# Seven-product blocks in a second FFN, an earlier copy of the first product, and two projections of head 1 moved

**Trace summary.** One profiled execution on the slowest core, in us unless ns is written; L12 is line 12 of the kernel. 1 busy time (PEld: TensorE's weight loads), 2 busy tenths in 40 slices (PEclk: granted clock), 3 DMA queues, 4 the chain that ended last, 5 costly groups with the idle time before them and its releaser, 6 DMA issues.

```text
span 2632.6 us, 40621 instructions
## 1 busy us (share of the span) xinstructions
PE 2517.7 (96%) x14679; PEld 2222.9 (84%) x14679; DVE 1600.8 (61%) x2500; ACT 876.1 (33%) x1358; POOL 441.2 (17%) x524
## 2 busy tenths in 40 slices
PE   6999999999899999999999999999799988999999
PEld 5888888888788888888788989898789986788887
DVE  6788766224678857882583746574777775433332
ACT  1333223222533322331241423233455553322221
POOL 2022112001211211220100000001478751000000
PEclk6899999999899999999999999999899999899999
DMA  6355433221054544542121212122111101233232
GB/s 219 108 148 164 138 120 112 63 66 54 17 153 140 168 122 132 148 141 66 32 64 57 79 55 73 48 80 64 48 41 32 48 19 56 69 97 103 88 105 87
DMA packets 363899, 238.73 MB, mean 91 GB/s; under 512 B 7633, under 2 KB 362546, under 8 KB 363826
## 3 DMA queue, kind: packets, MB, share of 16 engines
q1 hardware_dynamic: 361984, 237.01, 30.8%
q10 hardware_dynamic: 1842, 0.77, 0.2%
HBM read 235.65 MB, written 2.10 MB: 90 GB/s over the span
## 4 chain that ended last, share of the span: by engine, by line
PE 83%; DVE 8%; issue 3%; ACT 3%; POOL 1%; DMA 1%; DVEq 0%; ACTq 0%; SPq 0%; POOLq 0%
PE pu L1212 61%; PE pu L1360 6%; PE pv L1495 5%; PE pu L1220 3%; DVE h_lo L2050 1%; PE pu L1532 1%; DVE xn L2042 1%; PE pu L1513 1%; PE pv L1523 1%; POOL sqa L632 1%; PE pv L1288 1%; DVE w_lo L1791 1%; DVE w_raw L1778 1%; DVE prod L1827 1%; PE pu L1619 1%
## 5 line engine op out<-in xcount | busy, mean ns | idle before, releaser
L1212 PE MATMUL pu<-h_hi,w_hi 128*128 128x512 f32 x1776 | 506.9, 350 | 2.1 <-DVE w_lo L1739 1.8
L1212 PE MATMUL pu<-h_hi,w_lo 128*128 128x512 f32 x1776 | 505.7, 349 | 0.0
L1212 PE MATMUL pu<-h_lo,w_hi 128*128 128x512 f32 x1776 | 505.3, 349 | 0.0
L1739 DVE TENSOR_TENSOR w_lo<-w_raw,w_hi 128x1024 fp32r<-128x1024 f32 (+3 forms) x228 | 310.5, 1362 | 241.6 <-ACT w_hi L755 234.3
L755 ACT ACTIVATE w_hi<-w_raw 128x1024 fp32r<-128x1024 f32 (+3 forms) x228 | 247.8, 1088 | 579.6 <-PE pu L1212 516.3
L1756 DVE SCALAR_TENSOR_TENSOR ada_acc<-ada_raw,cs,ada_acc 128x384 f32<-128x384 f32 x588 | 337.2, 615 | 10.8 <-DVE ada_acc L1756 1.8
L1212 PEld LDWEIGHTS pu<-h_hi,w_hi 128*128 128x128 f32 x1776 | 284.5, 188 | 49.4 <-DVE w_lo L1739 2.2
L1212 PEld LDWEIGHTS pu<-h_hi,w_lo 128*128 128x128 f32 x1776 | 284.9, 188 | 45.4
L1212 PEld LDWEIGHTS pu<-h_lo,w_hi 128*128 128x128 f32 x1776 | 283.6, 188 | 44.7
L1965 DVE SCALAR_TENSOR_TENSOR xT<-pu,gate,xT 128x512 f32 (+3 forms) x136 | 81.3, 633 | 338.7 <-PE pu L1212 335.7
L684 POOL TENSOR_TENSOR ada_acc<-ada_acc,ada_parts 128x768 f32<-128x768 f32 x84 | 142.4, 1696 | 709.3 <-ACT ada_parts L762 668.9
(11 more groups left out here) (266 smaller groups left out, 4552.5 us busy)
## 6 DMA issues: line engine op xcount, KB each, us to landing
w_raw<-in_ffn_w_in SPq DMA_DIRECT2D x138, 512.0 KB, 3.8
ada_raw<-in_ada_w SPq DMA_DIRECT2D x84, 768.0 KB, 4.6
w_raw<-in_ffn_w_out SPq DMA_DIRECT2D x48, 704.0 KB, 4.4
w_raw<-in_ffn_w_in SPq DMA_DIRECT2D x76, 256.0 KB, 3.0
w_raw<-in_diff_w_qkv SPq DMA_DIRECT2D x24, 512.0 KB, 5.3
first_h<-in_ada_w SPq DMA_DIRECT2D x4, 1536.0 KB, 19.1
w_raw<-in_ffn_w_out SPq DMA_DIRECT2D x16, 384.0 KB, 3.1
w_raw<-in_ffn_w_out SPq DMA_DIRECT2D x16, 320.0 KB, 3.0
```

The lines of the kernel that those rows point to most:

```text
L1212: last = pe.matmul(banks(ch, s_), w[:, j, :], r[:, SEG[s_]], start=(j == 0 and i == 0), stop=(j == k - 1 and i == 2))
L1739: dve.tensor_tensor(w_lo[:, ch, 0:k * P], w_raw[:, ch, 0:k * P], w_hi[:, ch, 0:k * P].bitcast(F32), ALU.subtract).then_inc(split_ready[ch], 1)
```

**Starting point.**

| what | value |
|---|---|
| median of 3 runs | 2634.98 us (2632.17 to 2635.6) |
| profiled execution | 2634.54 us, span 2632.6 us, granted clock 0.971 |
| TensorE matmuls busy | 2517.7 us (96%) |
| VectorE / ScalarE / GpSimd busy | 1600.8 / 876.1 / 441.2 us |
| DMA | 238.73 MB, mean 91 GB/s |
| chain that ended last | PE 83%, DVE 8%, issue 3%, ACT 3% |

**Task.**

```python
def swiglu(h, w_in, w_out):              # w_in 1024 x 5632, w_out 2816 x 1024, float32
    gate, up = jnp.split(h @ w_in, 2, axis=-1)
    return (jax.nn.silu(gate) * up) @ w_out

def ffn_half_step(xs, md, k, g, w_in, w_out):
    h = modulate(xs, g, md[3 * k], md[3 * k + 1])
    return xs + 0.5 * md[3 * k + 2] * swiglu(h, w_in, w_out)

    # diff_project, the attention mixer's q, k and v:
    qkv = (h @ w_qkv).reshape(b, n, 3, DIFF_HEADS, 2, DIFF_DH)
    q = rms_norm(qkv[:, :, 0], qk_g[0])
    k = rms_norm(qkv[:, :, 1], qk_g[1])
```

**Patch.** A class `Blocks` carries what was written out for the third FFN, and the same functions now also run the fourth, with halves of 256 tokens and buffers of its own: 3 whole pairs, 19 block pairs, four parts in place of two. In each block pair (both FFNs) ScalarE's order differs: the first product is held before P4's weight copy and before the copy of the second half, and the copy `block_act_hi` of the first half moves from the end of a pair into the next. VectorE's `block_act_lo` of that half moves likewise. The 768-token sums' S4 is split inside the first pair, and the first `w_out` unit waits for C12, not C21. In the attention, tiles 0 and 1 of head 1 are projected before the q and k of head 0 are transposed.

```diff
-PAIRS = PAIR_FFN[3] + FFN_PAIRS
+PAIRS = PAIR_FFN[3] + BLK_PAIRS
...
+        B2 = Blocks(2, 3, b_hi, b_lo, (wx_hi, wx_lo), t_last, p_held, u_held,
...
+        B3 = Blocks(3, 5, c_hi, c_lo, (wx_hi3, wx_lo3), t_last3, p_held3, u_held3,
...
-            load_ffn(3)
+            load_block(B3)
...
-            def block_pair_act(g, f, first, nxt):
-
-                block_w_hi(g, P3, 0 if first else None)
+            def block_pair_act(B, g, f, first, nxt, sums=False):
+
                 if not first:
-                    block_silu(g - 1, 1)
-                block_w_hi(g, P4, 0 if first else None)
+                    block_act_hi(B, g - 1, f - 1, 0)
+                block_w_hi(B, g, P3, 0 if first else None)
                 if not first:
-                    block_act_hi(g - 1, f - 1, 1)
-                block_hold(g, 0, pu[:, 0], P1)
+                    block_silu(B, g - 1, 1)
+                block_hold(B, g, 0, pu[:, 0], P1)
+                if sums:
+                    act.wait_ge(blk_sum, 16)
+                    act.activation(B.s_hi[S4], B.s4_whole[:], ACT.Copy).then_inc(blk_shi, 1)
+                block_w_hi(B, g, P4, 0 if first else None)
+                if not first:
+                    block_act_hi(B, g - 1, f - 1, 1)
...
-                block_act_hi(g, f, 0)
...
+                if isinstance(h, int) and h == 0 and t >= QT:
+                    return
+                square_act(h, t)
...
+                    if isinstance(h, int) and h == 0:
+                        for t in range(QT, TT):
+                            square_act(0, t)
...
-            ffn_act(3, None)
+            block_act(B3)
...
+                    pe.wait_ge(blk_sil, 2 * (g0 + n) - 1)
+                    pe.wait_ge(blk_u, 5 * (g0 + n - 1) + C12 + 1)
+                    out_unit(0, 0)
+                    pe.wait_ge(blk_u, 5 * (g0 + n - 1) + C21 + 1)
+                    out_unit(1, 0)
...
-            def attn_pe(h, do_b, do_a, do_c):
+            def attn_pe(h, do_b, do_a, do_c, ahead=0):
...
-                    if do_a:
+                    if do_a and s >= ahead:
                         project(h, s)
...
             project_first()
             pe.wait_ge(qkv_out, TT)
+            project(1, 0)
+            project(1, 1)
             turn_qk(0)
-            attn_pe(1, True, True, False)
+            attn_pe(1, True, True, False, 2)
...
-            ffn_pe(3)
+            block_pe(B3)
...
-            def block_pair_dve(g, f, count, first, nxt):
+            def block_pair_dve(B, g, f, count, first, nxt, sums=False):
 
                 if not first:
-                    block_c21(g - 1)
-                block_t(g, T4)
-                block_w_lo(g, P3)
+                    block_c21(B, g - 1)
+                    block_act_lo(B, g - 1, f - 1, count - 1, 0)
+                block_t(B, g, T4)
+                block_w_lo(B, g, P3)
...
-                block_prod(g, 0)
-                block_act_lo(g, f, count, 0)
+                block_u(B, g, prod[:, B.halves[0]], P3, pu[:, 2], B.u_held[:, 0], U2)
+                block_prod(B, g, 0)
...
                         norm_rope(dve, rope_link, s - 2)
+                        if s < 4:
+                            head_w_lo(1, s - 2)
...
-            ffn_dve(3, None)
+            block_dve(B3)
```

More of the change, by code:

```diff
@@ L178, in build @@
         sums.close()
+        blk3 = ExitStack()
+        c_hi = sb("c_hi", [P, KP, NL], F32R, blk3)
+        c_lo = sb("c_lo", [P, KP, NL], F32R, blk3)
+        s_lat = sb("s_lat", [P, 4, HK, NL // 2], F32R, blk3)
+        p_held3 = sb("p_held3", [P, 2, NL // 2], F32, blk3)
+        u_held3 = sb("u_held3", [P, 2, NL // 2], F32, blk3)
+        t_last3 = sb("t_last3", [P, Q], F32, blk3)
+        wx_hi3 = sb("wx_hi3", [P, Q], F32R, blk3)
+        wx_lo3 = sb("wx_lo3", [P, Q], F32R, blk3)
+        sum_f323 = sb("sum_f323", [P, 4, 2, NL // 2], F32, blk3)
+        blk3.close()
         setup = ExitStack()
@@ L492, in build, with __init__, sums_at, parts @@
-        raw_of = {P1: 0, P2: 1, P3: 3}
-        sum_of = {P6: T2, P5: T1, P7: T3, P4: T4}
         def w_slot(t, x, p):
             return x[:] if p == P4 else t[:].rearrange("p a b -> p (a b)")[:, p * Q:(p + 1) * Q]
[L499 to L503, removed]
+        class Blocks:
+            def __init__(self, k, norm, hi, lo, wx, t_last_, p_held_, u_held_, s_hi, s_lo, temps, s4_whole, before):
+                self.k, self.norm, self.n, self.hn = k, norm, FFN_N[k], FFN_N[k] // 2
+                self.halves = (slice(0, self.hn), slice(self.hn, self.n))
+                self.hi, self.lo, self.wx, self.p_held, self.u_held = hi, lo, wx, p_held_, u_held_
+                self.s_hi, self.s_lo, self.temps, self.s4_whole = s_hi, s_lo, temps, s4_whole
+                self.g0, (self.sums0, self.shi0) = (k - BLK) * BLK_COUNT, before
+                self.t_buf = (w_raw[:, 0, 2 * Q:3 * Q], w_raw[:, 1, 2 * Q:3 * Q], t_last_[:], w_raw[:, 1, 2 * Q:3 * Q])
+                self.w_source = {P1: raw_quarter(GATE, 0), P6: self.t_buf[T2], P2: raw_quarter(GATE, 1), P5: self.t_buf[T1],
+                                 P7: self.t_buf[T3], P3: raw_quarter(UP, 1), P4: self.t_buf[T4]}
+                self.pair = PAIR_FFN[k]
+            def sums_at(self, i, jj):
+                return self.s4_whole[:, 2 * jj:2 * jj + 2, :] if i == S4 and self.s4_whole is not None else self.temps[:, i]
+            def parts(self):
+                return [(f0, kp, whole, self.g0 + g) for f0, kp, whole, g in BLK_PARTS]
@@ L576, in quarters @@
                                      wi[:, b * HK:(b + 1) * HK, ch * FC + f, :]).then_inc(blk_in[2 * ch + b], 16)
-                pair = PAIR_FFN[BLK]
+                pair = B.pair
                 for f in range(BLK_WHOLE):
@@ L581, in load_block @@
                     pair += 1
-                for f0, kp, whole, g0 in BLK_PARTS:
+                for f0, kp, whole, g0 in B.parts():
                     n = kp - whole
@@ L944, in block_pair_act, with block_sums_hi @@
                     split_hi(1, *nxt)
-                block_act_hi(g, f, 0)
[L947 to L955, removed]
+            def block_sums_hi(B, jj):
+                for n, i in enumerate((S1, S3, S2) if B.s4_whole is not None else (S1, S3, S2, S4)):
+                    act.wait_ge(blk_sum, B.sums0 + 8 * jj + 5 + n)
+                    act.activation(B.s_hi[i][:, 2 * jj:2 * jj + 2], B.sums_at(i, jj), ACT.Copy).then_inc(blk_shi, 1)
@@ L956, in block_act @@
+            def block_act(B):
+                b = B.pair
                 for f in range(BLK_WHOLE):
                     if f:
[L958 to L963, removed]
+                        block_sums_hi(B, f - 1)
+                    ahead = (lambda ch: block_ahead_hi(B, B.g0, b + BLK_WHOLE, ch)) if f == BLK_WHOLE - 1 else None
+                    silu_pair(b + f, f, B.n, DC, B.k, f, (False, False), f == 0, ahead)
@@ L964, in block_act @@
                 pair = b + BLK_WHOLE
-                for f0, kp, whole, g0 in BLK_PARTS:
+                for f0, kp, whole, g0 in B.parts():
                     n = kp - whole
-                    block_pair_act(g0, whole, True, None)
+                    block_pair_act(B, g0, whole, True, None, f0 == 0 and B.s4_whole is not None)
                     with act.Fori(1, n - 1) as i:
[L969 to L972, removed]
+                        block_pair_act(B, g0 + i, whole + i, False, None)
+                    block_pair_act(B, g0 + n - 1, kp - 1, False, (pair, kp))
+                    block_act_hi(B, g0 + n - 1, kp - 1, 0)
+                    block_silu(B, g0 + n - 1, 1)
+                    block_act_hi(B, g0 + n - 1, kp - 1, 1)
@@ L977, in out_pair @@
                             if ahead:
-                                block_ahead_hi(g0 + n, pair + OUT_PAIRS, ch)
+                                block_ahead_hi(B, g0 + n, pair + OUT_PAIRS, ch)
                             else:
                                 split_hi(ch, pair + m + 1, kp)
-                        if last:
-                            square_out(FFN_NORM[BLK], pair + m, m)
+                        if last and B.k < 3:
+                            square_out(FFN_NORM[B.k], pair + m, m)
                     with act.Fori(0, OUT_PAIRS - 1) as m:
                         out_pair(m)
-                    if last:
-                        tail_act(FFN_NORM[BLK])
+                    if last and B.k < 3:
+                        tail_act(FFN_NORM[B.k])
+                    elif last:
+                        for run in range(2):
+                            for t in range(QT):
+                                copy_out(act, o_early, run, t)
                     else:
@@ L1342, in ffn_pe, with block_pe @@
                         turn_out(2)
-            def block_pe():
+            def block_pe(B):
                 rows = (slice(0, HK), slice(HK, DC))
-                x_of = {P1: [t[:, rows[0], BLK_HALF[0]] for t in (h_hi, h_lo)], P2: [t[:, rows[1], BLK_HALF[0]] for t in (h_hi, h_lo)],
```

(118 more changed lines are left out.)

150 lines of the change are left out of this document (75 added, 75 removed).

**Effect.** Run time went up by 0.88%.

The changed kernel takes 2655.58 us (median of 4, 2653.85 to 2660.09); the kernel before, on the same chip, 2633.57 us. The ratio is 1.0088, 95% interval 1.0069 to 1.0107: slower by 0.9%, 22 us, where 2 us less was forecast, and above the range's end of 2651 us.

What follows compares the result with a forecast made beforehand. TensorE was taken to bound nearly all of the span, with VectorE setting the last FFN's block pairs. The terms 15 - 13 - 4 = -2 us gave 2633 us, range 2612 to 2651 us.

Steps and rivals of the forecast that it cites:

- 15 us lost in the last FFN: Last FFN: 19 block pairs held by VectorE, not TensorE; inner pairs plus 15, part ends minus 6, sums perhaps plus 6.
- 13 us won in the 768-token block stage: 768-token block stage: copying the first product at once ends TensorE's 0.9 us wait a pair, some 13 us over 19 pairs.
- 4 us by the moved projections: Attention: two head 1 projections, 4.46 us each, fill a gap where TensorE is little busy; 4 us gained of 9.
- The middle pair: Block pair inside a part, last FFN: VectorE 10.9 us busy plus about 1.5 us of waits, 12.4 us.
- The eight pairs at the ends of parts: Last FFN: these block pairs are lighter and gain 0.8 us each, minus 6 us.
- the sums and part ends: Last FFN: sums made beside the whole pairs and four part ends add perhaps 6 us.
- The prediction's own slower case: Last FFN: 12.4 us in all 19 pairs, late-freed weight transfers add waits; grows 32 us, 2650 us; slower given 0.33.
- the eleven inner pairs: Last FFN, pairs inside a part: 12.4 us each, 1.4 us over the old pair, plus 15 us.

**Why the prediction was wrong.**

The forecast was 2 us less: 15 us lost in the last FFN, 13 us won in the 768-token block stage, 4 us by the moved projections. Measured by stretches of the two traces it was 51 us lost, 24.5 us won, and nothing. So the last FFN was mis-sized by 36 us, and 11.5 us more than forecast in the 768-token stage hid a part of that.

**Main cause, shown.** Computing 19 column pairs of the last FFN as seven block products over 256 tokens takes TensorE from a stream of 11.0 us a pair to a closed round of 12.7 us, in which VectorE comes only at the end of its queue to the sum that the pair's last product waits for. Per pair VectorE has eleven operations on weights (four sums, seven subtractions that form the rests) of 0.69 us that are as long for 256 tokens as for 384, and nine on tokens of 0.42 us. As each starts a little before the one ahead has ended, they keep VectorE busy for 10.35 us, with 2.3 us of waits in between, against 10.0 us of matmuls. With the last FFN put back to whole pairs the kernel took 2607.5 us, so the blocks there cost 48 us. With six of the seven rests cut to a quarter (2.2 us of VectorE's time a pair) the changed kernel took 2625.5 us, 30 us less, and its inner pairs 11.5 us; without one of the four weight transfers of each pair 2648.6 us, and with ScalarE's copy of the fifth product (P5, the fourth to run, for whose copy TensorE waits before it adds into the same bank) moved ahead 2653.4 us, the last not told apart from the changed kernel's 2655.6 us. Even with the rests cut and that transfer left out, the pair came down to 11.04 us and the kernel to 2614.5 us, still 7 us above the kernel with whole pairs.

**The middle pair: the right mechanism, with luck in the number.** The forecast held that VectorE and not TensorE would set the pair, busy for 10.9 us with 1.5 us of waits, 12.4 us. Measured were 10.35 and 2.3 us, 12.7 us at full clock: the two terms are off by 0.55 and 0.8 us in opposite directions. Its operations on 256 elements take 0.42 us, as interpolated. TensorE's matmuls of 256 columns step at 0.119 us, 10.0 us a pair, where 0.116 and 9.8 us were taken. The Trainium skill, "VectorE: DVE Perf Modes", section "The TRN2 errata — SBUF-src ops pay a fixed extra latency per instruction", gives (N + 151)/0.96 ns for a float32 `tensor_tensor` of N elements. By that formula it is an estimated 691 ns at 512 elements and 424 ns at 256, and the trace agrees with 0.69 and 0.42 us. So half the elements cost 0.42 us and not 0.35.

**The step that failed: the pairs at the ends of parts and the beginning.** The block pairs come in four parts, each followed by its `w_out` matmuls. The eight pairs at the ends of parts were said to gain 6 us by being lighter for VectorE, and the sums and part ends to cost 6 us: together nothing. They cost 29 us. The last pairs of parts take 11.0 to 11.7 us, 1.6 us lost in all, and each of the three crossings from one part to the next loses 6 to 7 us, 18.5 us: VectorE must add up the last output unit and split weights for two pairs at once, and the weights of the first pairs can only be loaded when the last `w_out` weights have been split. The chain after, at such a crossing (start us, us, what):
```profile
2337.85 0.75 DVE xT L2032
2338.60 0.94 DVE w_lo L1797
...
2340.53 3.52 DMA w_raw<-in_ffn_w_in
...
2344.15 0.69 DVE w_raw L1836
2344.84 0.61 DVE w_lo L1849
```
Then TensorE stands still for 2.45 and 2.62 us within the first pair, first for the sum of the last output unit, then for the copy of the fifth product. In the 768-token stage the crossings between parts go without a pause. A product lasts 2.1 us there and 1.4 us here, which fits; no run isolates it. The beginning, up to the first block pair, adds 8.5 us. By the trace, without a run of its own, that is the sums of activations: twelve VectorE operations of 0.6 to 0.7 us for each of two whole pairs, beside 11.0 us of matmuls, behind which TensorE pauses for 2.6 and 3.5 us. A gain or a cost that depends on an engine's slack can't be carried over from a stage in which that engine had slack. The prediction's own slower case (12.4 us in all 19 pairs, transfers freed late, 2650 us) named late transfers, and comes within 6 us of the time. That is in part luck: it has the last FFN grow by 32 us and not 51, and takes off 17 us elsewhere and not 24.5.

**A cost not foreseen: the clock.** After the two pauses the granted clock drops. Four stretches of 4 us of the changed kernel (stretch and length, busy us and instructions of PE, PEld, DVE, ACT and POOL, granted clock, DMA share, GB/s):
```profile
2353.60:2357.60 4.00, 2.31 (x20) 2.10 (x18) 2.56 (x6) 0.82 (x3) 0.00 (x0) 1.00 0.66 196
2357.60:2361.60 4.00, 3.07 (x17) 3.01 (x18) 3.83 (x8) 1.92 (x5) 0.00 (x0) 0.72 0.24 68
2361.60:2365.60 4.00, 4.00 (x31) 4.00 (x31) 2.30 (x6) 2.24 (x5) 0.00 (x0) 0.85 0.01 3
2365.60:2369.60 4.00, 4.00 (x36) 4.00 (x35) 3.31 (x7) 1.07 (x3) 0.00 (x0) 1.00 0.45 131
```
A mean of 0.72 is part of the stretch at 1.2 GHz and the rest at 2.4 GHz; 17 matmuls are under way in 3.1 busy us there, where 36 are in 4.0 us at full clock. Each of the three crossings ends in such a drop. Two more come in the midst of a part, behind pauses of at most 1.8 us:
```profile
2374.17:2410.60 36.43, 30.27 (x243) 29.29 (x244) 29.29 (x57) 17.58 (x39) 0.00 (x0) 1.00 0.26 76
2410.60:2414.00 3.40, 3.40 (x18) 3.40 (x17) 3.06 (x6) 0.79 (x2) 0.00 (x0) 0.50 0.00 0
```
Five inner pairs, at 13.1 to 13.8 us beside 12.69 us, have such a stretch in them. With them the eleven inner pairs are 21.5 us longer, where 15 were forecast and 18.5 would be at 12.68 us each.

**The 768-token block stage: mechanism right, term too small.** The forecast took the recorded wait for ScalarE's copy of the first product, 0.9 us a pair read from four pairs. That is 17 us over 19 pairs, of which it counted 13 without a reason given; measured were 24.5 us. The chain after runs through whole parts without a break, where before it broke in each pair:
```profile
1449.14 88.43 PE pu L1406 x504
1537.57 49.93 PE pu L1257 x288
1587.50 73.69 PE pu L1406 x420
```
TensorE's idle time fell from 20.0 to 1.5 us. Of the 20.0 us, 14.9 were the copy and 5.1 were waits of 1.2 to 1.4 us at each part's first `w_out` unit, which the estimate left out. The other 6 us aren't recorded as idle: each pause also shows the matmul ahead of it to its end (0.34 us in place of a step of 0.175) and a first step of 0.28 us after it, together 0.27 us. There were 23 pauses before and there is one after; 22 at 0.27 us are an estimated 6 us. The stage's other moves (VectorE's order, the place where the last activation sum is split, the earlier start of the first `w_out` unit) came with the earlier copy, and no run separates them from it.

**The projections: the gap was filled and nothing gained.** Two projections of head 1 were moved into a gap ahead of the attention's scores. Of 9 us of matmuls put there, 4 us were to be gained; it was 0: from the first matmul of head 0's projection to the end of head 1's transposes it is 1903.73 - 1825.21 = 78.5 us after and 1929.94 - 1851.21 = 78.7 us before. The old pause of 13.8 us became three, of 4.5 us for VectorE's weight rest, 2.0 us and 3.7 us, ahead of and between the first scores, which now run without projections beside them. With the last FFN put back to whole pairs, the kernels with and without the move took 2607.5 and 2607.8 us, and the same distance was 80.3 and 80.4 us.

**Open:** what holds the pair at 11.0 us when VectorE is relieved and the transfer is gone, where TensorE waits 0.8 us a pair for ScalarE's copy again; and whether fewer parts would save the crossings, which was not tried.

**What to carry to other kernels.**

Seven products for eight trade matmul columns (19 us here in the ideal, 11.0 against 10.0 us in 19 pairs) for element-wise work that grows with the weights and not with the tokens; add up the element-wise engine's whole round per block, fixed parts and waits included, and take the trade only where it fits well inside the matmuls' time (12.05 us busy beside 14.7 us of matmuls did, 10.35 us and 2.3 us of waits beside 10.0 us did not). Price the first and last rounds of every part by themselves. When a list of waits names one engine, ask what stood ahead of it in its own queue before moving its work.

**What the runs showed of the hardware.**

- A pause of TensorE costs 0.27 us more than its recorded length at full clock (384 columns: 0.34 us for the matmul ahead of it and 0.28 us for the first step behind it, where the step is 0.175 us). By that, the 22 pauses that went out of the 768-token stage had hidden an estimated 6 us in the busy time.
- Two pauses of 2.45 and 2.62 us within 11 us were followed by a granted clock of 0.72 and 0.85 in the next 8 us. Pauses of 1.6 and 0.5 us in every pair left it at 1.00 for 36 us (2374.17 to 2410.60), and then, behind a pause of 1.8 us, it fell to 0.50 all the same (2410.60 to 2414.00). So in this trace pauses of under 2 us didn't keep the clock up for good.
- A 256 KB transfer issued when its buffer was freed took 3.06 us to land, and VectorE had other work for all but 0.3 us of it; with VectorE relieved by 2.2 us a pair, 0.7 us showed.
